# Weights of the second tile's first units in space of their own, earlier write-backs, and 99 extra matmuls in the first tile

### Which function is being tuned?

```python
def reference(x, meta_tokens, ...):
    h = concatenate([meta, x], axis=1)                       # (B, N_META+SEQ, D)
    for l in range(DEPTH):                                   # DEPTH = 1
        u = rmsnorm(h, norm_mix_g[l])
        q_pre, f_pre, i_pre, og_pre, xp, ga, gb = jnp.split(u @ w_in[l], SPLIT_IDX, axis=-1)
        o = hgrn2_mixer(q_pre, f_pre, i_pre, lbs[l])         # recurrence over chunks, 8 heads
        o = rmsnorm(o per head, hg_norm_g[l])
        ya = (o * jax.nn.sigmoid(og_pre)) @ w_br_hgrn[l]
        yb = pool_mixer(xp, w_pool_grp[l], pool_scale[l]) @ w_br_pool[l]
        mixed = jax.nn.sigmoid(ga) * ya + jax.nn.sigmoid(gb) * yb
        h = h + mixed @ w_out[l]
        u = rmsnorm(h, norm_ffn_g[l])
        h = h + (jax.nn.silu(u @ w_ffn_gate[l]) * (u @ w_ffn_up[l])) @ w_ffn_down[l]
    return rmsnorm(h, final_norm_g)[:, N_META:]
```

### What does the change do?

Six units of the second tile (F, V and Q of its first head) get slots of their own in the `ACT` buffers, which the first tile's feed-forward part writes for the first time later; the first write to them now waits until those units are used. Their loads stand in SyncE's queue from the third BH step of the first tile on. Write-backs of feed-forward units stand in the queue no later than a modelled 10 us behind the issue of their load. The first six D steps of the first tile move from the start of the third tile's mixer stretch to the end of the second's. Where the plan has TensorE idle for over 0.6 us in the first tile's mixer, matmuls of step kind W fill half of the planned time; their results have no reader.

```diff
--- before.py
+++ after.py
@@ -24,8 +24,10 @@
 UW = 1024
 NEXTRA = 7
 NSLOT = 14
+NAHEAD = 6
 NDENSE = 5
 LAG = 8
+LANDING = 10.0
 POOL_FROM = 2
 MARGIN = 0.8
 LOAD_US = 2.3
@@ -75,11 +77,13 @@
 
 
 
+
 UNITS = {"XP": "WXP{}", "F": "WF{}", "Q": "WQ{}", "OG": "WOG{}", "GB": "WGB{}", "BP": "WBP{}", "GA": "WGA{}",
          "BH": "WBH{}", "OP": "WO{}", "FG": "WG{}", "FU": "WU{}"}
 DENSE = ("XP", "GP", "F", "Q", "OG", "V", "GB", "BP", "GA", "BH", "OP", "FG", "FU", "D")
 NORM_MM = {("N1", 0), ("N1", 1), ("N1", 2), ("N2", 0), ("N2", 1), ("N3", 0)}
 LAST = NT - 1
+MM_SINGLES = 8 * len(NORM_MM)
 X1_AFTER, X2_AFTER = ("O", 0, 5), ("FU", 0, 15)
 
 
@@ -244,6 +248,8 @@
     if kind == "u2":
         return "v", 0.69, 7.0, "", [("rN2", t, 0)] + ([("FU", t - 1, NFC - 1)] if t else [])
     if kind == "ac":
+        if (t, i) == (0, 0):
+            return "v", 0.63, 2.5, "", [("sl", 0, 0), ("FU", 0, 0), ("F", 1, 0), ("V", 1, 0), ("Q", 1, 0)]
         return "v", 0.63, 2.5, "", [("sl", t, i), ("FU", t, i)] + (all_of("D", t - 1, 24) if t and i == 0 else back("ac", t, i, 1, NFC))
     if kind == "dd":
         return "v", 0.62, 2.5, "", [("D", t, 3 * i + 2)]
@@ -270,6 +276,7 @@
         self.bank, self.before, self.held, self.at = {}, {}, {}, 0
         self.mm_left = sum(norm_groups(*x) for x in NORM_MM)
         self.units, self.landed = [], 0.0
+        self.warm = 0
 
     def expect(self, kind, t, i, more=()):
         key = (kind, t, i)
@@ -402,6 +409,13 @@
             assert limit < self.now + 200, (step, [x for x in self.inputs(*step) if x not in self.done])
             self.run(limit)
         begin = max(self.now, self.when(step, margin))
+        if t == 0 and ("XP", 0, 0) in self.done and self.mm_left == MM_SINGLES - 8 and begin - self.now > 0.6:
+            for k in range(int((begin - self.now) / 0.42)):
+                self.steps.append(("W", 0, self.warm))
+                self.start["W", 0, self.warm] = self.now
+                self.now += 0.21
+                self.done["W", 0, self.warm] = self.now
+                self.warm += 1
         for u in units_of(kind, i) if t == 0 else ():
             n = len(self.units)
             self.landed = max(self.landed + LOAD_US, self.units[n - NSLOT - NEXTRA] + 4.0 if n >= NSLOT + NEXTRA else 14.0)
@@ -539,6 +553,8 @@
     p.flush("N2", 0)
     for m in range(1, NT + 1):
         down = [("D", m - 2, i) for i in down_order()] if m >= 2 else []
+        if m == 2:
+            down = down[6:]
         up = [(k, m - 1, fc) for fc in range(NFC) for k in ("FG", "FU")]
         outp = [("OP", m - 1, j) for j in range(8)] if m >= 2 else []
         if m >= 2:
@@ -549,6 +565,8 @@
         for s in down[:6]:
             p.put(*s)
         work = outp + down[6:] + up
+        if m == 1:
+            work += [("D", 0, i) for i in down_order()[:6]]
 
         def fill(k):
             for _ in range(k):
@@ -617,11 +635,14 @@
         NORMS.append((_k, _t, _i // 8))
 
 
+AHEAD = (("F", 1, 0), ("V", 1, 0), ("Q", 1, 0))
+
+
 def unit_slots():
 
 
     order, slot, before, held = [], {}, {}, {}
-    ring, extra = 0, 0
+    ring, extra, ahead = 0, 0, 0
     for kind, t, i in STEPS:
         for k, name in enumerate(units_of(kind, i)):
             key = (kind, t, i, k)
@@ -631,6 +652,9 @@
             elif t == 0 and UIDX[name] < UIDX["WG16"]:
                 s = NSLOT + extra % NEXTRA
                 extra += 1
+            elif (kind, t, i) in AHEAD:
+                s = NSLOT + NEXTRA + ahead
+                ahead += 1
             else:
                 s = ring % NSLOT
                 ring = s + 1
@@ -714,11 +738,14 @@
     for k in range(3):
         at(0.05 + 0.01 * k, "cst", 0, k)
     for n, key in enumerate(FIRST):
-        at(min(ISSUE[n + LAG] if n + LAG < len(FIRST) else 1e9, END[key[:3]] + 0.1) + 0.1, "wb", 0, n)
+        when = ISSUE[n + LAG] if n + LAG < len(FIRST) else 1e9
+        if key[0] in ("FG", "FU", "D"):
+            when = min(when, ISSUE[n] + LANDING)
+        at(min(when, END[key[:3]] + 0.1) + 0.1, "wb", 0, n)
     for n, (key, _) in enumerate(UORDER):
         if key[1]:
             prev = USED_BEFORE[key]
-            at(END[prev[:3]] + 0.3, "load", key[1], n)
+            at(END[prev[:3]] + 0.3 if prev else END["BH", 0, 2] + 0.01 * n, "load", key[1], n)
     at(END[X1_AFTER], "x", 1, 0)
     at(END[X2_AFTER] + 12.0, "x", 2, 0)
     for t in range(NT - 1):
@@ -816,6 +843,7 @@
         st_out = [sem(f"o{i}") for i in range(NH)]
         e_out = [[sem(f"e{i}{j}") for j in range(2)] for i in range(2)]
         w_in = {(c, s): sem(f"{c}{s}") for c in "vwb" for s in range(NSLOT + NEXTRA) if c != "w" or s < NSLOT}
+        ahead_in = sem("ahead")
 
         FA, BA = Arena(fa_t, FSZ), Arena(ba_t, BSZ)
         KA_, P_, O_, PN_, NB_ = 6, 7, 6, 5, 4
@@ -863,6 +891,7 @@
         ONESB = BA.alloc(128)
         RM = {n: (ACT[NFC - 1] if n == NTF and n not in SIZES[1:] else BA.alloc(n)) for n in sorted(set(SIZES))}
         WSLOT = [Buf(wr_t, i * UW, UW) for i in range(NSLOT)] + [Buf(fa_t, HBLK[2].off + i * UW // 2, UW, True) for i in range(NEXTRA)]
+        WSLOT += [Buf(ba_t, ACT[0].off + i * UW, UW) for i in range(NAHEAD)]
         IDENT = HBLK[1].sub(0, CB_TOT)
         NRST = {"N1": RSTD[0], "N2": RSTD[1], "N3": RSTD[2]}
 
@@ -936,6 +965,9 @@
         def tensor_program(e):
             def unit(kind, t, i, k=0):
                 key = (kind, t, i, k)
+                if (kind, t, i) in AHEAD:
+                    e.wait_ge(ahead_in, 16 * NAHEAD)
+                    return WSLOT[SLOT[key]]
                 e.wait_ge(w_in["v" if t == 0 else "w", SLOT[key]], 16 * LOADS[key])
                 return WSLOT[SLOT[key]]
 
@@ -1020,6 +1052,8 @@
                     if b:
                         e.wait_ge(nl_ok[b[0]], b[1] + 1 + b[2])
                     e.matmul(ps[PN_][:, 0:n], lhsT=ONESB.ap(), rhs=SQ[2 + i % 2].ap(0, n), start=True, stop=True).then_inc(pn_mm, 1)
+                elif kind == "W":
+                    e.matmul(ps[NB_][:, 0:n], lhsT=ONESB.ap(), rhs=U[0].ap(0, n), start=True, stop=True)
                 elif kind in ("GB", "GA"):
                     out = bank(kind, t, i)
                     project(out, unit(kind, t, i), U, lo, n).then_inc({"GB": gb_mm, "GA": ga_mm}[kind], 1)
@@ -1382,6 +1416,10 @@
                     e.wait_ge(fu_mm, NFC * t + i + 1)
                     if t and i == 0:
                         e.wait_ge(dn_mm, 24 * t)
+                    elif i == 0:
+                        e.wait_ge(f_mm, 8 + 1)
+                        e.wait_ge(v_mm, 14 + 7)
+                        e.wait_ge(q_mm, 8 + 1)
                     e.tensor_tensor(out=ACT[i].ap(lo, n), in0=ps[BANK["FU", t, i]][:, 0:n - lo], in1=SG[i % 2].ap(lo, n), op=ALU.mult).then_inc(ac_ok, 1)
                 elif kind == "dd":
                     a, b = cols("D", t, 3 * i)
@@ -1521,12 +1559,13 @@
                     key, name = UORDER[i]
                     u, slot, prev = UIDX[name], SLOT[key], USED_BEFORE[key]
                     m = WU[u][4] * WU[u][5]
-                    e.wait_ge(*unit_done(*prev))
-                    if prev[1] == 0:
-                        e.wait_ge(w_in["b", slot], 16 * LOADS[prev])
+                    if prev:
+                        e.wait_ge(*unit_done(*prev))
+                        if prev[1] == 0:
+                            e.wait_ge(w_in["b", slot], 16 * LOADS[prev])
                     if t == 1:
                         e.wait_ge(w_in["b", SLOT[landed[name]]], 16 * LOADS[landed[name]])
-                    e.dma_start(out=WSLOT[slot].ap(0, m), in_=wsc[u, :, 0:m]).then_inc(w_in["w", slot], 16)
+                    e.dma_start(out=WSLOT[slot].ap(0, m), in_=wsc[u, :, 0:m]).then_inc(w_in["w", slot] if slot < NSLOT else ahead_in, 16)
                 elif kind == "x":
                     s, n = t % NH, SIZES[t]
                     if t == 1:
```

### What does the profiler show before the change?

How to read it: one execution, slowest core, us unless ns; L and a number is a source line. 1 busy time by engine, 2 the same in 40 slices (tenths; PEclk the granted TensorE clock), 3 DMA queues, 4 the chain that set the end, 5 groups by cost and what they waited for, 6 DMA issues and landing times.

```text
span 2177.0 us, 38442 instructions; the slowest of 8 cores (2168.3 to 2177.0 us)
## 1 busy us (share of the span) xinstructions
PE 2074.2 (95%) x11476; PEld 1109.5 (51%) x11476; DVE 1006.8 (46%) x1722; ACT 1059.5 (49%) x1530; POOL 598.9 (28%) x705
## 2 busy tenths in 40 slices
PE   6677998899999999999999999999999999999998
PEld 3333454455555555555555555555555555555557
DVE  4654364336523752366236733573357434742323
ACT  4742574257633773367326832584267425752021
POOL 4111011011233414241424241524142414221500
PEclk9889999999999999999999999999999999999999
DMA  9999888776855575557555666567555755565577
GB/s 197 216 189 218 226 183 189 201 180 180 270 166 169 160 220 163 174 154 221 160 180 154 187 198 178 155 173 213 178 156 156 228 176 158 160 192 174 175 203 216
DMA packets 232789, 405.26 MB, mean 186 GB/s; under 512 B 24208, under 2 KB 66704, under 8 KB 232592
## 3 DMA queue, kind: packets, MB, share of 16 engines
q1 hardware_dynamic: 210080, 364.55, 56.3%
q0 software_dynamic: 20880, 36.32, 11.4%
q10 hardware_dynamic: 1632, 1.94, 0.3%
HBM read 385.94 MB, written 53.08 MB: 202 GB/s over the span
## 4 chain that ended last, share of the span: by engine, by line
PE 85%; DMA 9%; ACT 2%; issue 2%; DVE 1%; SPq 1%; ACTq 0%; DVEq 0%; POOL 0%; POOLq 0%
PE psa L952 75%; DMA wsc<-wr 4%; DMA wr<-wpk 3%; PE psa L971 3%; PE psa L972 3%; PE psa L994 1%; DMA wr<-wsc 1%; SPq L1519 1%; PE psa L1013 1%; PE psa L1003 1%; PE psa L1011 1%; PE psa L1022 1%; DMA fa<-xT 1%; ACT L1128 0%; PE psa L1070 0%
## 5 line engine op out<-in xcount | busy, mean ns | idle before, releaser
L952 PE MATMUL psa<-ba,wr 128*128 128x452 bf16 (+3 forms) x8556 | 1668.7, 352 | 38.5 <-DMA wr<-wsc 18.8
L952 PEld LDWEIGHTS psa<-ba,wr 128*128 128x128 bf16 x8556 | 829.5, 98 | 788.1 <-issue 61.4
L1492 POOL TENSOR_TENSOR fa<-fa 128x452 f32<-128x452 f32 x160 | 160.2, 1002 | 331.4 <-DVE fa L1344 171.3
L1385 DVE TENSOR_TENSOR ba<-psa,fa 128x452 bf16<-128x452 f32 (+1 forms) x198 | 124.4, 630 | 262.2 <-PE psa L952 225.4
L1338 DVE SCALAR_TENSOR_TENSOR fa<-fa,psa 128x452 f32<-128x452 f32 (+1 forms) x144 | 90.5, 628 | 285.3 <-PE psa L952 274.6
L1187 ACT ACTIVATE fa<-psa 128x452 f32<-128x452 f32 (+1 forms) x198 | 108.6, 550 | 231.1 <-PE psa L952 229.5
L1182 ACT ACTIVATE fa<-psa 128x452 f32<-128x452 f32 (+1 forms) x144 | 79.1, 550 | 288.1 <-PE psa L952 288.0
L1316 DVE SCALAR_TENSOR_TENSOR fa<-fa,psa 128x128 f32<-128x128 f32 x288 | 99.5, 346 | 120.1 <-PE psa L1003 98.8
L1277 POOL TENSOR_TENSOR fa<-fa 128x452 bf16<-128x452 f32 x56 | 65.8, 1175 | 320.3 <-DVE fa L1338 320.3
L1242 POOL TENSOR_TENSOR ba<-fa 128x452 bf16<-128x452 f32 x56 | 70.2, 1254 | 245.4 <-ACT fa L1142 177.8
L1288 DVE TENSOR_TENSOR_SCAN fa<-ba,fa 128x452 f32<-128x452 bf16 (+1 forms) x72 | 83.0, 1153 | 89.9 <-ACT fa L1136 89.9
(11 more groups left out here) (94 smaller groups left out, 1897.2 us busy)
## 6 DMA issues: line engine op xcount, KB each, us to landing
wr<-wsc SPq DMA_DIRECT2D x1040, 256.0 KB, 2.9
wr<-wpk POOLq DMA_DIRECT2D x79, 256.0 KB, 20.6
wsc<-wr SPq DMA_DIRECT2D x79, 256.0 KB, 8.8
fa<-xT SPq DMA_DIRECT2D x8, 1808.0 KB, 10.5
wr<-wsc SPq DMA_DIRECT2D x72, 192.0 KB, 2.5
outT<-fa SPq DMA_DIRECT2D x7, 1808.0 KB, 11.3
fa<-wpk POOLq DMA_DIRECT2D x49, 256.0 KB, 10.6
wsc<-fa SPq DMA_DIRECT2D x49, 256.0 KB, 7.7
```

Of the source, the lines that this page charges most:

```text
L952: last = e.matmul(out[:, 0:b - a], lhsT=w.ap(k * 128, (k + 1) * 128), rhs=s.ap(a, b), start=start and k == 0, stop=stop and k == len(src) - 1)
L1385: e.tensor_tensor(out=ACT[i].ap(lo, n), in0=ps[BANK["FU", t, i]][:, 0:n - lo], in1=SG[i % 2].ap(lo, n), op=ALU.mult).then_inc(ac_ok, 1)
L1492: e.tensor_tensor(out=(SQB if p else SQA).ap(0, n - lo), in0=x[kc].ap(lo, n), in1=x[kc].ap(lo, n), op=ALU.mult).then_inc(ps_ok[k], 1)
```

### How fast was the old version?

| what | value |
|---|---|
| time, median of 3 runs | 2190.37 us (2190.01 to 2190.49) |
| the profiled execution's own time | 2178.57 us |
| its span, slowest core | 2177.0 us (cores 2168.3 to 2177.0) |
| TensorE (PE) busy | 2074.2 us, 95% |
| VectorE (DVE), ScalarE (ACT), GpSimd (POOL) busy | 46%, 49%, 28% |
| granted TensorE clock, mean of the slowest core | 0.986 |
| line 952 (the projections), 128x452 from `wr` | 8556 matmuls, mean 352 ns, idle before them 38.5 us |
| TensorE's share of the chain that ended last | 85%; DMA 9% |

### Faster or slower?

Run time went down by 1.2%.

The changed kernel took 2163.57 us (median), the kernel before 2190.19 us: 26.6 us less, a ratio of 0.9882 with a 95% interval of 0.9862 to 0.9901. The forecast was 2170 us.

The account below looks back on a forecast made before the run. TensorE, busy for 95% of the span, was taken to set the time. The terms, 9 + 6 + 4 + 1 = 20 us off 2190.4, gave 2170 us, with a range of 2158 to 2184.

Parts of the forecast that it names:

- First term: Start of the second tile: separate space for F, V and Q gains 9 us of 13.5, some 2 us of wait returning.
- Second term: GP's 5.78 us wait for pooled rows: six D units of 1.7 us run before it, 6 us gained, nothing paid back.
- Third term: Later waits for weights, 6.8 us, from reloads held up behind write-backs: early write-backs should take 4 us of this.
- Fourth term: 99 extra matmuls hold up the clock at 128 to 138 us: perhaps 3 us, less misplaced ones, counted 1 us.
- The way to the other side: First tile: crowded DMA queues land raw weights late, near 2198 us; chance of slower by over 0.2%: 0.07.

### Why the prediction came out as it did

**The main cause.** The 26.6 us come from two parts of the change. Write-backs of the feed-forward units that stand earlier in SyncE's queue brought 13.3 us when put alone into the kernel before (2176.82 against 2190.09 us), and moving them back in the changed kernel cost 17 us. Slots of their own for the second tile's first six units brought 8 to 10 us alone (2179.94 against 2190.09 us), and taking them away cost 11 to 12 us (2175.55 us). The moved D steps (part of the feed-forward part's down projection) and the 99 extra matmuls brought nothing that can be told: the kernels without them took 2165.36 and 2164.79 us, with ratios to the kernel before within 0.0001 of the changed kernel's. Alone, the two working parts add up to 22 to 24 us, each known to some 4 us; a kernel with both and without the other two parts was not run.

**The total and its direction held.** 20 us off was forecast, 26.6 us came, inside the range of 2158 to 2184 us. That the sum came so near is in part luck: it had four terms, of which one was sized well, one came out 9 to 13 us too low, one counted 6 us that never came because its mechanism failed, and the last was too small to be measured. The two misses lie on opposite sides and offset each other in part.

**First term, the start of the second tile: held.** The forecast was 9 us gained out of a wait of 12 us and its low clock, with some 2 us coming back. Taking the own slots away cost 11 to 12 us and putting them in alone brought 8 to 10. The stretch from the first tile's last norm matmul to the second tile's V step went from 13.1 to 1.9 us, and the next one grew from 19.0 to 20.2 us, so 1 us came back. The reason given for the 2 us does not stand in the trace: the last of the multiplies that make U2, the input of the feed-forward units, were said to run until about 221.5 us, and on the slowest core before the sixth ended at 215.8 and the last two at 230.8 us. The 12 us were one core's value: in the first trace this wait took between 7.5 and 12.5 us over the cores. Part of the gain is the clock. The eight matmuls of F, the second tile's first step, took 3.17 us behind the wait and 1.69 us without it. The Trainium skill, in TensorE: Matmul & The Clock Gate, section "Wait — 56ns, not 53.3ns?", gives a start-to-start distance of columns / 1.2 GHz cold and columns / 2.4 GHz + 2.5 ns warm. By that rule eight matmuls of 452 columns take 3.0 and 1.53 us from the first one's start to the start of what follows. The trace agrees: before the change the matmul behind the slow group started 2.96 us after the group's first (221.13 to 224.09 us), and the one behind a fast group 1.53 us (256.43 to 257.96 us). The 3.17 and 1.69 us include the last matmul's run to its end.

**Second term, the wait of GP (the step on the pooled rows): the step failed.** The prediction had six D steps fill 5.8 us of waiting, and since other D steps take their place later, "nothing is paid back". It counted 6 us. The wait did go, and 5.4 us of waits for weights stood in its place (0.22, 3.71 and 1.43 us on the slowest core). In all eight cores' median the stage grew by 10.2 us, for 44 matmuls of about 0.2 us, 8.9 us of work; the later stage shrank by 11.0. With the D steps put back the 5.8 us wait was the only one in the stage and the time was the same within the measurement (2165.36 us). So the waits for weights come with the moved steps. The likely reason is that six more units must be loaded from the f32 weights and written back just there: the DMA share from 345 to 440 us lay between 0.90 and 1.01 over the cores with them and between 0.82 and 0.92 without. No run changes these loads alone, so that part is not shown.

**Third term, the write-backs: the mechanism was right, and its size was off by a factor of three to four.** The forecast took 4 us out of 6.8 us of waits for weights on the slowest core; alone the earlier write-backs measured 13.3 us. Two things made 6.8 us wrong as a bound. The granted clock was low as well (0.93 over 345 to 440 us before, 0.98 after): on that core the merge stage (the steps from GP to the next tile's V) took 68.5 us before, and no core of the changed kernel took less than 56.2, so 12.3 us could be won there and not 6.8. And the first trace was of an execution 12 us faster than the timed median: the stage's median over the cores was 64.3 us in it, 68.4 in a second trace of the same kernel, with 70.8 on its slowest core, and 56.9 after the change. The row that would have sized it was the queue's own: SyncE's queue stood 47.0 us waiting for write-backs from 345 to 440 us with the DMA engines 0.76 busy, 10.0 us after the change, and 47.0 us again with the late write-backs back. Late write-backs also hold up GpSimd's loads of new feed-forward units. With them in the changed kernel, GpSimd waited 80.0 us for write-backs ahead of such loads from 212 to 345 us on the slowest core, against 50.0 us without, and 4 us more were lost in the stage of the second tile's eight heads, a loss that no wait before the change showed. The prediction's fear for this term, that a write-back put in line before its unit has landed blocks the loads behind it, came true only in part: the queue waited 10.9 us for units to land from 345 to 440 us in the changed kernel, and 20.5 us with the early write-backs alone, and both were faster. The Trainium skill, in Perfetto Trace Analysis, section "Optimization Strategy", says that a kernel can have several regimes in which the most contended engine is not the same. The traces agree: on one core of the kernel before the DMA share was 0.93 over the first 400 us, with TensorE busy for 314.27 of them, and 0.60 from 800 to 1200 us, where TensorE was busy for 397.86 of 400 us.

**Fourth term, the extra matmuls: next to nothing, as forecast, but not for the reason given.** 1 us was forecast as 3 us of clock less what misplaced matmuls cost; the times with and without them, 2163.57 and 2164.79 us, can't be told apart. The granted clock at 128 to 138 us did rise from 0.58 to 1.00, and the first tile's heads ended 3.4 us earlier with the extra matmuls than without (136.7 against 140.1 us). Nothing of it was left 28 us later: the next norm needs the second tile's input, whose load landed late with or without them, and the first matmul of that norm started at 164.6 us with them and at 163.7 without. The wait for it had a median of 8.6 us over the cores with them and of 2.5 us without.

**The way to the other side** was that write-backs and loads ahead would crowd the first tile's DMA queues, with a time near 2198 us. It did not come. The later arrival of the second tile's input looked like that at first, since the norm that needs it started at 161.4 us before and 164.6 after. It is not caused by the change: in the second trace of the unchanged kernel that norm started at 164.5 us. Nor did the input's load take longer: 34.0 us in the median of the cores in the first trace before, 33.3 after.

Not tried: whether an earlier load of the second tile's input turns the 3 us of the extra matmuls, and part of the wait for it (8.6 us in the median), into time, and whether write-backs in a queue other than that of the reloads would do as well as earlier ones.

### What carries over to other kernels?

Before sizing a wait for data, read the queue that issues it: a queue that stood waiting for 47 us with the DMA engines 0.76 busy was worth 13 us here, where the idle time of one core's matmuls showed 6.8. Give the write-back of a buffer a place in the queue near the time its data lands (here 10 us behind the load's issue in the plan), and not where its slot is needed. Before moving work into a gap, or making the run-up to a wait faster, ask which transfer ends the next wait: the moved steps and the extra matmuls both only met the next one sooner.

### What did the runs show that was not expected?

- The unchanged kernel's stages differed most between cores and executions where transfers are waited for: over 16 cores in two traces the heads of the second tile took 106.6 us every time, and the merge steps between 61.7 and 72.7 us. In the changed kernel the latter lay between 56.2 and 58.0 us, so the change also took away most of the spread of this stage.
- The load of 1808 KB for the second tile's input took 35.3 us from issue to landing on the slowest core before, with the DMA share near 1.06, and 38.6 us on the slowest core after; the median of the eight such loads before is 10.5 us.
